# A hybrid decoder layer on eight cores: the mixer cut into a front and a back, and the residual tails of one block laid over the front of the next

## The chip, the cores and the metric

One Trainium2 chip, all 8 of its cores. The batch has 8 sequences and each core works on one of them, with the same program and no exchange between cores. The metric is the device time of the slowest core in microseconds (us). Before the change it is 3293.74 us, the median of three runs (3289.65 to 3295.96).

## What is computed

A sequence of 4096 tokens (16 learned meta tokens are put in front and dropped at the end) goes through one layer of width 1024. Cut to what matters here:

```python
h = layer_norm(concat([meta, x]), ln_in_g, ln_in_b)          # LN-in
proj = h @ w_in + b_in                                       # 1024 -> 2320
o_s = sliding_window_gqa(q_s, k_s, v_s, sinks)               # SWA: 8 heads, window 128, ALiBi, meta keys
o_g = rms_norm(chunked_gla(q_g, k_g, v_g, log_g)) * silu(r_g)  # GLA: gated linear attention, a state carried on
h = layer_norm(ALPHA * h + concat([o_s, o_g]) @ w_out, ln1_g, ln1_b)       # LN1
h = layer_norm(ALPHA * h + swiglu(h, w_gate, w_up, w_down), ln2_g, ln2_b)  # LN2; hidden width 2816
```

Every token's row passes three layer norms. The GLA state goes from chunk to chunk, so the mixer (the projection, SWA and GLA) runs in the order of the sequence; the feed-forward part (FFN) of a block depends on that block alone.

## The kernel before

**Blocks and tiles.** A core takes its 4096 tokens in 8 blocks of 512, and a block in 4 tiles of 128 tokens. All work on a block falls into four generators, which yield after each small unit so that the host code can weave them into one program:

- `mixer_head(b)`, 63 units. For each tile, `ln_in_tile` loads x into one of two buffers XS0, XS1 and normalizes it (statistics on VectorE, L385 to L388; rsqrt and scaling on ScalarE, L390 to L396; times gain on VectorE, L398; plus bias on GpSimd, L400), and `transpose_tile` turns it into HT0 with TensorE (L421), half of the result moved by ScalarE (L428) and half by VectorE (L431). That is 8 units. `m_qk` makes SWA's v, q and k in 11 units. Then `merge(m_gla, m_swa)` alternates 28 GLA units (7 per tile) with 16 SWA units (4 per tile); the last 12 are GLA alone.
- `ffn(b)`, 44 units: 22 pairs of gate and up projections (L437 with WGU; each writes two of the PSUM banks PB4 to PB7), then 22 steps of the down projection (L766), which accumulates in PB4 to PB7. The gated product is kept in AT, the sum with the residual in H.
- `post_f(b)`: LN2 on the four tiles of H and their store to `out` (queued on GpSimd), and, since the residual of the next mixer needs LN-in of x once more, LN-in of tiles 0 and 1 of the next block into XT, which is AT0 to AT7 read as float32. Tiles 2 and 3 of that residual are still in XS0 and XS1. It goes phase by phase over its 6 tiles: statistics (`ln_a`), rsqrt (`ln_b`), scaling on ScalarE (`ln_n`, L798), times gain on VectorE (`ln_g`, L802), plus bias on GpSimd (`ln_bias`, L805). That is 27 units.
- `tails(b)`, not a generator: the output projection of the mixer with W_OUT into all eight PSUM banks, the residual sum on VectorE (L858), LN1 in the same phases, and the transposes of H into HT1, which FFN reads.

**What sets the order.** Each engine has one queue and works it in program order; waits are on semaphores of the engine or transfer that made the data. `Prog.op` only adds the waits. So the order on each engine is the order in which the host code calls the generators:

```python
interleave(mixer_head(0), None, [casts(), casts_more(), post_f(-1)])
tails(-1)
for b in range(nblk):
    gm = mixer_head(b + 1) if b + 1 < nblk else None
    interleave(gm, ffn(b), [post_f(b)])
    if b + 1 < nblk:
        tails(b)
```

`interleave` takes one mixer unit, then FFN units until the share of FFN done is that of the mixer units over 0.62 x 63 (so FFN is through after 40 of 63 units), and from then one unit of `post_f` after each mixer unit; what is left is put behind. `casts` copies the FFN weights to DRAM in bfloat16 through GpSimd's DMA queue, once, during block 0.

A tile in GLA goes: VG projection, gate, cumulated gate, q and k projections (8 small VectorE operations, L594 and L597), scores, output and state (L612 to L634, with the RMS sum on TensorE, L629), output gate `mrg` (L437, then ScalarE L644 and VectorE L647, L650, which writes OGT). The end of `mrg` of tile 3 is the end of the mixer of a block on TensorE.

Of the kernel before, what the change touches and what calls it, by code (L numbers as in the profile page):

```python
# [7 lines left out]
F32 = mybir.dt.float32  # L8
# [187 lines left out]
def _build(nblk, debug=False, stage=99):  # L196
# [25 lines left out]
    with ExitStack() as es:  # L222
# [86 lines left out]
        def bl(*names):  # L309
            return [B[n] for n in names]  # L310
# [46 lines left out]
        def casts_more():  # L357
            return iter(())
# [160 lines left out]

        def mixer_head(b):  # L520
            def tick():
# [5 lines left out]
            for j in range(4):  # L527
# [266 lines left out]
        def ln_c(L, lb):  # L794
            pass
# [10 lines left out]

        XTB = [bl("AT0", "AT1", "AT2", "AT3"), bl("AT4", "AT5", "AT6", "AT7")]

        def post_f(b):
# [33 lines left out]
        def tails(b):  # L843
            XA = [(XT[0], XTB[0]), (XT[1], XTB[1]), (XS[0][:, :], bl("XS0")), (XS[1][:, :], bl("XS1"))]
            for j in range(4):
                tc = slice(j * 128, (j + 1) * 128)
                for hf in range(2):
                    cs = slice(hf * 512, (hf + 1) * 512)
                    pbi = 2 * j + hf
                    P.op("pe", lambda e, tc=tc, cs=cs, pbi=pbi: mm_group(e, PB[pbi][:, :],  # L850
                         [((OST[:, kk, tc] if kk < 4 else OGT[:, kk - 4, tc]), W_OUT[:, kk, cs]) for kk in range(8)]),
                         reads=bl(f"OST{j}", f"OGT{j}", "W_OUT"), writes=bl(f"PB{pbi}"))
            for j in range(4):
                xs, xb = XA[j]
                for hf in range(2):
                    cs = slice(hf * 512, (hf + 1) * 512)
                    pbi = 2 * j + hf
                    P.op("dve", lambda e, j=j, cs=cs, pbi=pbi, xs=xs: e.scalar_tensor_tensor(  # L858
                        out=H[:, j, cs], in0=xs[:, cs], scalar=ALPHA, in1=PB[pbi][:, :], op0=ALU.mult, op1=ALU.add),
                        reads=xb + bl(f"PB{pbi}"), writes=bl(f"H{j}"))  # L860
            items = [(H[:, j, :], bl(f"H{j}"), 2) for j in range(4)]
            stats = [ln_a(t, tb) for (t, tb, gi) in items]
            for (L, lb) in stats:
                ln_b(L, lb)
            for (L, lb) in stats:
                ln_c(L, lb)
            for (t, tb, gi), (L, lb) in zip(items, stats):
                ln_n(t, tb, L, lb)
            for (t, tb, gi) in items:
                ln_g(t, tb, gi)  # L870
            for (t, tb, gi) in items:
                ln_bias(t, tb, gi)
            for j in range(4):
# [8 lines left out]

        NM_UNITS = 63.0
        F_FRAC = 0.62

# [6 lines left out]

        def interleave(gm, gf, extras):
            nm = nf = 0
            fl = gf is not None
            el = [True] * len(extras)
            if gm is not None:
                for _ in gm:
                    nm += 1
                    while fl and nf / 44.0 <= nm / (F_FRAC * NM_UNITS):  # L900
                        fl = step(gf)
                        nf += 1
                    if not fl:
                        for i, g in enumerate(extras):
                            if el[i]:
                                el[i] = step(g)
                                if el[i] and getattr(g, "double", False):
                                    el[i] = step(g)
            while fl:
                fl = step(gf)  # L910
            for i, g in enumerate(extras):
                while el[i]:
                    el[i] = step(g)
# [38 lines left out]
```

How the kernel before makes its waits and increments, by code:

```python
                def f(e):  # L126
                    for waits, fn, inc in self.q[name]:
                        for t in waits:
                            e.wait_ge(t.sem, t.val)
                        if fn is not None:
                            ins = fn(e)
                            ins.then_inc(inc[0], inc[1])
```

## Time and profile before

| | |
|---|---|
| median of 3 runs | 3293.74 us |
| the profiled execution's own time | 3290.54 us |
| its span on the slowest core (core 2) | 3289.0 us |
| spans of the eight cores | 3273.2 to 3289.0 us |
| granted TensorE clock, mean over the span | 0.812 to 0.814 of full |
| busy share: TensorE, VectorE, ScalarE, GpSimd | 68%, 36%, 26%, 16% |
| DMA, mean rate | 64 GB/s |

The profile is of one execution on the slowest core. "PE" is TensorE's matmuls, "PEld" its weight loads, DVE is VectorE, ACT ScalarE, POOL GpSimd. "PEclk" is the clock that TensorE was granted as a share of 2.4 GHz: 1.00 is that level, 0.50 the other one, 1.2 GHz, and a value between is a mean over a stretch that had both. No engine and no queue is full over the whole span, so the end is set by chains of waits inside each stage. The work repeats with a period of 368.6 us from block 1 on.

### The profile page before, as it was taken

What the parts mean: (1) busy time and instruction counts of PE and PEld (TensorE: products, weight loads), DVE (VectorE), ACT (ScalarE), POOL (GpSimd) and SP (SyncE); (2) the same over time, 40 slices, a digit from 0 to 9 for tenths busy, and PEclk for the clock granted to TensorE, in tenths of its full rate; (3) what the DMA queues carried; (4) which work ended last, traced back from release to release, by engine and by line L of the source; (5) the groups of instructions that cost most, each with busy time, mean ns of one, the idle gap of its engine ahead of it and who ended that gap; (6) DMA issues with size and microseconds to landing.
All of it is one profiled execution on the core that took longest, in us unless ns stands there. A gap on an engine that the chain in (4) does not pass through costs nothing.

```text
span 3289.0 us, 36040 instructions; the slowest of 8 cores (3273.2 to 3289.0 us)
## 1 busy us (share of the span) xinstructions
PE 2236.3 (68%) x11766; PEld 1135.3 (35%) x11766; DVE 1191.6 (36%) x1944; ACT 869.0 (26%) x1560; POOL 509.8 (16%) x345
## 2 busy tenths in 40 slices
PE   0131665987579865986579765986579765987585
PEld 0020342443334342443334343433334333433331
DVE  0120325224532345224532445324532445224532
ACT  0120223223332233223232233223332233223211
POOL 0033302011310122011310122011310122011301
PEclk9965667997789867997789877996789877996797
DMA  7067602220122102220122102210132102320042
GB/s 132 26 70 72 83 1 77 85 67 23 45 96 84 52 26 77 95 59 20 45 96 85 51 26 77 100 58 17 45 102 81 49 26 77 100 58 29 26 138 86
DMA packets 120549, 210.88 MB, mean 64 GB/s; under 512 B 55944, under 2 KB 62105, under 8 KB 120367
## 3 DMA queue, kind: packets, MB, share of 16 engines
q1 hardware_dynamic: 61938, 167.64, 15.9%
q0 software_dynamic: 58432, 40.93, 7.8%
q8 instruction: 102, 1.67, 0.2%
q14 instruction: 77, 0.63, 0.1%
HBM read 215.91 MB, written 34.08 MB: 76 GB/s over the span
## 4 chain that ended last, share of the span: by engine, by line
PE 58%; DVE 11%; ACT 9%; issue 8%; DMA 7%; POOL 5%; DVEq 0%; ACTq 0%; SPq 0%; POOLq 0%
PE PB L437 34%; PE PB L766 10%; DMA wgu_s<-w_ffn_gate 3%; PE PB L629 2%; POOL XS L400 2%; PE PB L421 2%; POOL H L805 2%; DMA BCOL<-b_in 1%; PE PB L569 1%; ACT GB L644 1%; PE PB L727 1%; PE PB L730 1%; DVE OGT L650 1%; PE PB L720 1%; PE PB L723 1%
## 5 line engine op out<-in xcount | busy, mean ns | idle before, releaser
L437 PE MATMUL PB<-HT,WGU 128*128 128x512 bf16 x2816 | 665.4, 395 | 19.0 <-DVE VS L526 8.6
L437 PEld LDWEIGHTS PB<-HT,WGU 128*128 128x128 bf16 x2816 | 277.9, 101 | 389.1 <-issue 106.5
L437 PE MATMUL PB<-HT,W_IN 128*64 128x128 bf16 (+3 forms) x3776 | 400.5, 274 | 8.7 <-DVE OST L735 7.5
L766 PE MATMUL PB<-WD,AT 128*128 128x512 bf16 x1408 | 368.7, 409 | 9.1 <-DVE H L773 2.7
L437 PEld LDWEIGHTS PB<-HT,W_IN 128*64 128x64 bf16 (+2 forms) x3776 | 296.4, 122 | 134.6 <-issue 75.5
L703 POOL TENSOR_TENSOR PT<-PT,MCUR 128x512 bf16<-128x512 bf16 x64 | 74.1, 1159 | 1410.1 <-ACT PT L702 1410.1
L752 DVE SCALAR_TENSOR_TENSOR SGF<-SGF,PB 128x512 f32<-128x512 f32 x176 | 121.0, 687 | 458.4 <-ACT SGF L751 458.4
L805 POOL TENSOR_TENSOR H<-H,LNC 128x1024 f32<-128x1024 f32 x64 | 178.4, 2802 | 686.9 <-DVE H L802 686.5
L734 DVE RECIPROCAL RDEN<-PB 128x256 f32<-128x256 f32 x64 | 112.5, 1757 | 298.6 <-PE PB L730 298.5
L766 PEld LDWEIGHTS PB<-WD,AT 128*128 128x128 bf16 x1408 | 135.5, 104 | 202.2 <-issue 85.8
L421 PE MATMUL PB<-IDENT,XS 128*128 128x128 f32 x256 | 55.8, 391 | 206.2 <-POOL XS L400 206.2
L751 ACT ACTIVATE SGF<-PB 128x512 f32<-128x512 f32 x176 | 105.1, 597 | 313.4 <-PE PB L437 298.6
L421 PE MATMUL PB<-IDENT,H 128*128 128x128 f32 x256 | 61.9, 423 | 151.7 <-POOL H L805 151.5
L400 POOL TENSOR_TENSOR XS<-XS,LNC 128x1024 f32<-128x1024 f32 (+1 forms) x33 | 77.4, 2347 | 523.4 <-DVE XS L398 523.3
L437 PE MATMUL PB<-W_IN,HT 128*128 128x128 bf16 (+2 forms) x768 | 123.0, 319 | 35.6 <-DVE OGT L650 30.7
L629 PE MATMUL PB<-SQ,ONESF 128*128 128x512 f32 x64 | 65.4, 1126 | 104.5 <-ACT SQ L628 104.5
L754 DVE SCALAR_TENSOR_TENSOR AT<-SGF,PB 128x512 bf16<-128x512 f32 x176 | 121.0, 688 | 38.7 <-PE PB L437 31.8
L802 DVE TENSOR_TENSOR H<-H,LNC 128x1024 f32<-128x1024 f32 x64 | 123.5, 1963 | 19.9 <-ACT H L798 19.9
L720 PE MATMUL PB<-PT,VS 128*64 128x256 bf16 x128 | 41.6, 325 | 130.5 <-POOL PT L703 72.5
L702 ACT ACTIVATE PT<-PB 128x512 bf16<-128x512 f32 x64 | 38.2, 597 | 319.1 <-PE PB L693 305.5
L421 PEld LDWEIGHTS PB<-IDENT,XS 128*128 128x128 f32 x256 | 45.7, 205 | 218.9 <-issue 217.8
L421 PEld LDWEIGHTS PB<-IDENT,H 128*128 128x128 f32 x256 | 50.1, 223 | 164.3 <-issue 164.3
(144 smaller groups left out, 2684.4 us busy)
## 6 DMA issues: line engine op xcount, KB each, us to landing
WGU<-wgu_s SPq DMA_DIRECT2D x176, 512.0 KB, 3.4
WD<-wd_s SPq DMA_DIRECT2D x176, 256.0 KB, 2.6
XS<-x SPq DMA_DIRECT2D x32, 512.0 KB, 4.6
out<-H POOLq DMA_DIRECT2D x32, 512.0 KB, 3.0
AT<-x SPq DMA_DIRECT2D x16, 512.0 KB, 5.4
wgu_s<-w_ffn_gate POOLq DMA_DIRECT2D x22, 256.0 KB, 5.5
wgu_s<-w_ffn_up POOLq DMA_DIRECT2D x22, 256.0 KB, 5.0
wd_s<-w_ffn_down POOLq DMA_DIRECT2D x22, 256.0 KB, 9.1
```

The lines of the kernel that those rows point to most:

```text
L400: P.op("pool", lambda e: e.tensor_tensor(out=dst, in0=dst, in1=LNC[0:np_, gi + 1, :], op=ALU.add), reads=wb + bl("LNC"), writes=wb)
L421: i = e.transpose(out=PB[pb][:, k * 128:(k + 1) * 128], in_=src[:, kk * 128:(kk + 1) * 128], identity=IDENT[:])
L437: i = e.matmul(out_ap, lhsT=l, rhs=r, start=(idx == 0), stop=(idx == n - 1))
L629: P.op("pe", lambda e: e.matmul(PB[0][:, :], lhsT=ONESF[:, :], rhs=SQ[:, :], start=True, stop=True), reads=bl("SQ", "CONST"), writes=bl("P ...
L720: e.matmul(o, lhsT=VS[:, j + 1, k * 64:(k + 1) * 64], rhs=ptc[:, :, hf, :], start=True, stop=False)
L734: P.op("dve", lambda e: e.reciprocal(out=RDEN[:, 0:256], in_=PB[3][:, 256:512]), reads=bl("PB3"), writes=bl("RDEN"))
L751: P.op("act", lambda e, pg=pg: e.activation(out=SGF[:], in_=PB[pg][:, :], func=AF.Tanh, scale=0.5), reads=bl(f"PB{pg}"), writes=bl("SGF"))
L752: P.op("dve", lambda e, pg=pg: e.scalar_tensor_tensor(out=SGF[:], in0=SGF[:], scalar=1.0, in1=PB[pg][:, :], op0=ALU.add, op1=ALU.mult), re ...
L754: P.op("dve", lambda e, fc=fc, pu=pu: e.scalar_tensor_tensor(out=AT[:, fc, :], in0=SGF[:], scalar=0.5, in1=PB[pu][:, :], op0=ALU.mult, op1 ...
L766: i = e.matmul(PB[4 + j][:, :], lhsT=AT[:, fc, j * 128:(j + 1) * 128], rhs=WD[wb][:, sub, :], start=(fc == 0), stop=(fc == NFC - 1))
L802: P.op("dve", lambda e: e.tensor_tensor(out=t, in0=t, in1=LNC[:, gi, :], op=ALU.mult), reads=tb + bl("LNC"), writes=tb)
L805: P.op("pool", lambda e: e.tensor_tensor(out=t, in0=t, in1=LNC[:, gi + 1, :], op=ALU.add), reads=tb + bl("LNC"), writes=tb)
```

## The change

`mixer_head` is cut in two: `mixer_front` (LN-in, transposes and `m_qk`, 19 units) and `mixer_back` (GLA and SWA, 44 units). `tails` becomes a generator of 29 units, uses PB4 to PB7 alone (in two pairs of tiles), and is taken two units at a time after each unit of the front of the next block. FFN and `post_f` go with the back only; FFN is through after 31 of its 44 units. XT has four tiles (AT0 to AT15), so `post_f` normalizes 8 tiles instead of 6 (35 units instead of 27), and the residual reads XT alone. Line numbers in the changed file are 2 higher from `mixer_back` on (L802 is L804, L805 is L807).

```diff
-        XT = [AT[:, 4 * i:4 * i + 4, :].bitcast(F32).rearrange("p a b -> p (a b)") for i in range(2)]
+        XT = [AT[:, 4 * i:4 * i + 4, :].bitcast(F32).rearrange("p a b -> p (a b)") for i in range(4)]
...
-        def mixer_head(b):
+        def mixer_front(b):
...
             yield from m_qk(b)
+
+        def mixer_back(b):
             yield from merge(m_gla(b), m_swa(b))
...
             if b + 1 < nblk:
-                for j in range(2):
+                for j in range(4):
                     T = 4 * (b + 1) + j
                     P.dma("sp", XT[j], x[T * 128:(T + 1) * 128, :], writes=XTB[j])
                     items.append((XT[j], XTB[j], 0, None))
...
         def tails(b):
-            for j in range(4):
...
-                    pbi = 2 * j + hf
...
+            for pair in range(2):
+                for jj in range(2):
+                    j = 2 * pair + jj
...
+                        pbi = 4 + 2 * jj + hf
...
+                    yield 1
+                for jj in range(2):
...
+                            out=H[:, j, cs], in0=XT[j][:, cs], scalar=ALPHA, in1=PB[pbi][:, :], op0=ALU.mult, op1=ALU.add),
+                            reads=XTB[j] + bl(f"PB{pbi}"), writes=bl(f"H{j}"))
+                    yield 1
...
-                transpose_tile(H[:, j, :], bl(f"H{j}"), HT1, bl(f"HT1_{j}"), j, (2 * j, 2 * j + 1))
+                transpose_tile(H[:, j, :], bl(f"H{j}"), HT1, bl(f"HT1_{j}"), j, (4 + 2 * (j % 2), 5 + 2 * (j % 2)))
+                yield 1
...
-        NM_UNITS = 63.0
-        F_FRAC = 0.62
+        NM_UNITS = 44.0
+        F_FRAC = 0.7
...
-        interleave(mixer_head(0), None, [casts(), casts_more(), post_f(-1)])
-        tails(-1)
+        cg = casts()
+        PRINT_UNITS = [debug]
+        interleave(mixer_front(0), None, [cg], drain=False)
+        interleave(mixer_back(0), None, [cg, post_f(-1)])
         ckpt(2)
         for b in range(nblk):
-            gm = mixer_head(b + 1) if b + 1 < nblk else None
-            interleave(gm, ffn(b), [post_f(b)])
-            if b + 1 < nblk:
-                tails(b)
+            interleave(mixer_front(b + 1) if b + 1 < nblk else None, None, [tails(b - 1)], estep=2)
+            interleave(mixer_back(b + 1) if b + 1 < nblk else None, ffn(b), [post_f(b)])
```

`interleave` gained `drain` (whether what is left of the extras is put behind) and `estep` (how many units of each extra follow one mixer unit).

How this moves the instructions, at three places. First TensorE's queue at the end of a block's mixer. The first two rows are the end of the output projection (W_OUT). Before, all of it comes at once and the transposes of H follow:

```order
L437 MATMUL PB7<-W_OUT,OST 128x512 x4
L437 MATMUL PB7<-W_OUT,OGT 128x512 x4
L421 MATMUL PB0<-IDENT,H 128x128 x4
L421 MATMUL PB1<-IDENT,H 128x128 x4
L421 MATMUL PB2<-IDENT,H 128x128 x4
```

With the change, the output projection of tiles 0 and 1, then the transposes of tile 0 of the next block's x, then the output projection of tiles 2 and 3:

```order
L437 MATMUL PB7<-W_OUT,OST 128x512 x4
L437 MATMUL PB7<-W_OUT,OGT 128x512 x4
L421 MATMUL PB0<-IDENT,XS0 128x128 x4
L421 MATMUL PB1<-IDENT,XS0 128x128 x4
L437 MATMUL PB4<-W_OUT,OST 128x512 x4
L437 MATMUL PB4<-W_OUT,OGT 128x512 x4
```

So the second half of the output projection now stands behind the transposes of the next block's first tile.

Second, GpSimd's queue at the same place (names: H with LNC is the bias of LN2 or LN1, AT is XT, XS is LN-in of the front). Before:

```order
L805 TENSOR_TENSOR H<-H,LNC 128x1024
L98 DMA out<-H 128x1024
L805 TENSOR_TENSOR AT<-AT,LNC 128x1024 x2
L805 TENSOR_TENSOR H<-H,LNC 128x1024 x4
L400 TENSOR_TENSOR XS<-XS,LNC 128x1024 x4
```

With the change:

```order
L807 TENSOR_TENSOR H<-H,LNC 128x1024
L98 DMA out<-H 128x1024
L807 TENSOR_TENSOR AT<-AT,LNC 128x1024 x4
L400 TENSOR_TENSOR XS<-XS,LNC 128x1024 x4
L807 TENSOR_TENSOR H<-H,LNC 128x1024 x4
```

Four tiles of XT instead of two, and the four of the front now ahead of LN1's.

Third, VectorE's queue at the same place. Before (L802 is the gain of LN2 and of XT, L606 to L650 the last GLA tile, L858 the residual sum):

```order
L802 TENSOR_TENSOR AT<-AT,LNC 128x1024
L606 TENSOR_TENSOR AM<-PB0,MASKU 128x512
L623 TENSOR_TENSOR S32<-S32,EBL 64x512
L625 TENSOR_TENSOR S32<-S32,PB2 64x512
L634 SCALAR_TENSOR_TENSOR SQ<-PB1,BCOL,RSTD 128x512
L647 SCALAR_TENSOR_TENSOR GB<-GB,SQ 128x512
L650 SCALAR_TENSOR_TENSOR OGT<-PB3,BCOL,GB 128x128 x4
L858 SCALAR_TENSOR_TENSOR H<-AT,PB0 128x512
```

With the change, from the last operation of the mixer to the residual sum of the first tile (L862):

```order
L652 SCALAR_TENSOR_TENSOR OGT<-PB3,BCOL,GB 128x128 x4
L804 TENSOR_TENSOR H<-H,LNC 128x1024 x4
L804 TENSOR_TENSOR AT<-AT,LNC 128x1024 x4
L526 COPY VS<-VS 128x128
L385 BN_STATS LST9<-XS0 128x6
L386 BN_STATS LST9<-XS0 128x6
L387 BN_AGGR LST9<-LST9 128x2
L388 TENSOR_SCALAR LST9<-LST9 128x1
L398 TENSOR_TENSOR XS0<-XS0,LNC 128x1024
L431 CAST HT0<-PB1 128x4x128
L862 SCALAR_TENSOR_TENSOR H<-AT,PB4 128x512
```

The gains, which stood one by one among the operations of the last GLA tile, now all stand behind the mixer: eight of them, ahead of the next front's statistics and of the residual sum.

## Rows read from the trace of the kernel before

**Rows 1.** The page, busy time of the engines over the whole span:
```profile
PE 2236.3 (68%) x11766; PEld 1135.3 (35%) x11766; DVE 1191.6 (36%) x1944; ACT 869.0 (26%) x1560; POOL 509.8 (16%) x345
```
**Rows 2.** Windows of one period: start:end, length, busy time (instructions) by engine, clock, DMA
```profile
1231.30:1273.90 42.60, 21.73 (x96) 12.27 (x95) 26.00 (x39) 13.94 (x27) 12.09 (x4) 0.73 0.11 38
1273.90:1341.70 67.80, 46.26 (x192) 22.64 (x193) 27.07 (x43) 25.10 (x37) 9.40 (x4) 0.82 0.28 93
1341.70:1404.40 62.70, 62.70 (x305) 27.72 (x304) 17.16 (x26) 13.99 (x22) 0.00 (x0) 1.00 0.31 105
1404.40:1498.20 93.80, 82.35 (x430) 37.24 (x428) 23.72 (x40) 20.68 (x39) 11.32 (x10) 0.91 0.23 65
1498.20:1547.00 48.80, 30.73 (x180) 15.48 (x179) 25.84 (x55) 19.59 (x43) 6.83 (x6) 0.66 0.00 1
1547.00:1599.80 52.80, 32.74 (x266) 24.68 (x266) 28.13 (x41) 15.55 (x26) 17.21 (x10) 0.70 0.10 40
```
**Rows 3.** Timeline of TensorE: start, length, instruction, [idle before <-what ended it]
```profile
1228.63 2.67 PE L437 MATMUL PB<-HT,W_IN 128*128 128x128 bf16 x32
1261.87 1.94 PE L421 MATMUL PB<-IDENT,H 128*128 128x128 f32 x8 [15.89 <-POOL H L805]
1273.92 9.02 PE L437 MATMUL PB<-HT,WGU 128*128 128x512 bf16 x32 [1.22 <-DVE VS L526]
1282.78 1.04 PE L421 MATMUL PB<-IDENT,XS 128*128 128x128 f32 x8
```
**Rows 4.** Timeline of VectorE, the same stretch and the start of the next front:
```profile
1235.32 1.71 DVE L650 SCALAR_TENSOR_TENSOR OGT<-PB,BCOL,GB 128x128 bf16<-128x128 f32 x4
1246.15 0.69 DVE L858 SCALAR_TENSOR_TENSOR H<-XS,PB 128x512 f32<-128x512 f32 x1 [1.04 <-PE PB L437]
1256.94 8.94 DVE L802 TENSOR_TENSOR H<-H,LNC 128x1024 f32<-128x1024 f32 x4 [2.21 <-ACT H L798]
1273.58 0.69 DVE L385 BATCH_NORM_STATS2 LST<-XS 128x6 f32<-128x512 f32 x1
1278.04 1.23 DVE L398 TENSOR_TENSOR XS<-XS,LNC 128x1024 f32<-128x1024 f32 x1 [2.41 <-ACT XS L396]
1300.41 0.69 DVE L431 CAST HT<-PB 128x512 bf16<-128x512 f32 x1 [2.70 <-ACT HT L428]
```
**Rows 5.** Timeline of GpSimd, the same stretch, and the end of the program:
```profile
1258.31 12.09 POOL L805 TENSOR_TENSOR H<-H,LNC 128x1024 f32<-128x1024 f32 x4 [34.65 <-DVE H L802]
1279.41 2.36 POOL L400 TENSOR_TENSOR XS<-XS,LNC 128x1024 f32<-128x1024 f32 x1 [9.02 <-DVE XS L398]
...
3268.85 3.20 POOL L805 TENSOR_TENSOR H<-H,LNC 128x1024 f32<-128x1024 f32 x1 [155.21 <-DVE H L802]
3283.35 0.57 POOL L98 DMA_DIRECT2D out<-H  x1 [0.62 <-POOL H L805]
```
**Rows 6.** Timeline of TensorE in the front, transposes of tiles 1 and 2:
```profile
1298.26 1.94 PE L421 MATMUL PB<-IDENT,XS 128*128 128x128 f32 x8 [7.08 <-POOL XS L400]
1315.03 1.94 PE L421 MATMUL PB<-IDENT,XS 128*128 128x128 f32 x8 [7.08 <-POOL XS L400]
```
**Rows 7.** Timeline of TensorE: FFN between projections, and ten projections of block 0:
```profile
1343.50 3.62 PE L437 MATMUL PB<-HT,WGU 128*128 128x512 bf16 x16
1347.05 1.91 PE L437 MATMUL PB<-HT,W_IN 128*64 128x512 bf16 x8
...
228.66 18.11 PE L437 MATMUL PB<-HT,W_IN 128*64 128x512 bf16 x80
```
**Rows 8.** Timeline of TensorE: the two waits inside a GLA tile:
```profile
1453.38 2.04 PE L629 MATMUL PB<-SQ,ONESF 128*128 128x512 f32 x2 [3.93 <-ACT SQ L628]
1483.51 1.19 PE L452 MATMUL PB<-GB,TRI 128*128 128x256 f32 x2 [2.58 <-ACT GB L450]
```
**Rows 9.** Timeline of TensorE: first output projection of block 0, start of the last FFN:
```profile
492.87 1.03 PE L437 MATMUL PB<-W_OUT,OST 128*128 128x512 bf16 x4
3117.19 8.98 PE L437 MATMUL PB<-HT,WGU 128*128 128x512 bf16 x32 [1.25 <-DVE HT L431]
```

More of the change, by code:

```diff
@@ L805, in ln_bias @@
             P.op("pool", lambda e: e.tensor_tensor(out=t, in0=t, in1=LNC[:, gi + 1, :], op=ALU.add), reads=tb + bl("LNC"), writes=tb)
-        XTB = [bl("AT0", "AT1", "AT2", "AT3"), bl("AT4", "AT5", "AT6", "AT7")]
+        XTB = [bl(*[f"AT{4 * i + k}" for k in range(4)]) for i in range(4)]
         def post_f(b):
@@ L853, in tails @@
[L853 to L860, printed above, removed]
+            for pair in range(2):
+                for jj in range(2):
+                    j = 2 * pair + jj
+                    tc = slice(j * 128, (j + 1) * 128)
+                    for hf in range(2):
+                        cs = slice(hf * 512, (hf + 1) * 512)
+                        pbi = 4 + 2 * jj + hf
+                        P.op("pe", lambda e, tc=tc, cs=cs, pbi=pbi: mm_group(e, PB[pbi][:, :],
+                             [((OST[:, kk, tc] if kk < 4 else OGT[:, kk - 4, tc]), W_OUT[:, kk, cs]) for kk in range(8)]),
+                             reads=bl(f"OST{j}", f"OGT{j}", "W_OUT"), writes=bl(f"PB{pbi}"))
+                    yield 1
+                for jj in range(2):
+                    j = 2 * pair + jj
+                    for hf in range(2):
+                        cs = slice(hf * 512, (hf + 1) * 512)
+                        pbi = 4 + 2 * jj + hf
+                        P.op("dve", lambda e, j=j, cs=cs, pbi=pbi: e.scalar_tensor_tensor(
+                            out=H[:, j, cs], in0=XT[j][:, cs], scalar=ALPHA, in1=PB[pbi][:, :], op0=ALU.mult, op1=ALU.add),
+                            reads=XTB[j] + bl(f"PB{pbi}"), writes=bl(f"H{j}"))
+                    yield 1
@@ L861, in tails @@
             items = [(H[:, j, :], bl(f"H{j}"), 2) for j in range(4)]
-            stats = [ln_a(t, tb) for (t, tb, gi) in items]
+            stats = []
+            for (t, tb, gi) in items:
+                stats.append(ln_a(t, tb))
+                yield 1
             for (L, lb) in stats:
                 ln_b(L, lb)
-            for (L, lb) in stats:
-                ln_c(L, lb)
+            yield 1
             for (t, tb, gi), (L, lb) in zip(items, stats):
                 ln_n(t, tb, L, lb)
+                yield 1
@@ L869, in tails @@
             for (t, tb, gi) in items:
                 ln_g(t, tb, gi)
+                yield 1
             for (t, tb, gi) in items:
                 ln_bias(t, tb, gi)
+                yield 1
             for j in range(4):
@@ L876, in tails @@
                     P.dma("pool", dbg_h1[T * 128:(T + 1) * 128, :], H[:, j, :], reads=bl(f"H{j}"))
-                transpose_tile(H[:, j, :], bl(f"H{j}"), HT1, bl(f"HT1_{j}"), j, (2 * j, 2 * j + 1))
+                transpose_tile(H[:, j, :], bl(f"H{j}"), HT1, bl(f"HT1_{j}"), j, (4 + 2 * (j % 2), 5 + 2 * (j % 2)))
+                yield 1
         def run(gen):
@@ L891, in step, with interleave @@
                 return False
-        def interleave(gm, gf, extras):
+        def interleave(gm, gf, extras, drain=True, estep=1):
             nm = nf = 0
@@ L904, in interleave @@
                         for i, g in enumerate(extras):
-                            if el[i]:
-                                el[i] = step(g)
-                                if el[i] and getattr(g, "double", False):
+                            for _k in range(estep):
+                                if el[i]:
                                     el[i] = step(g)
@@ L910, in interleave @@
                 fl = step(gf)
-            for i, g in enumerate(extras):
-                while el[i]:
-                    el[i] = step(g)
-        interleave(mixer_head(0), None, [casts(), casts_more(), post_f(-1)])
-        tails(-1)
+            if drain:
+                for i, g in enumerate(extras):
+                    while el[i]:
+                        el[i] = step(g)
+            if PRINT_UNITS[0] and gm is not None:
+                print("interleave: mixer units", nm)
+        cg = casts()
+        PRINT_UNITS = [debug]
+        interleave(mixer_front(0), None, [cg], drain=False)
+        interleave(mixer_back(0), None, [cg, post_f(-1)])
         ckpt(2)
         for b in range(nblk):
-            gm = mixer_head(b + 1) if b + 1 < nblk else None
-            interleave(gm, ffn(b), [post_f(b)])
-            if b + 1 < nblk:
-                tails(b)
+            interleave(mixer_front(b + 1) if b + 1 < nblk else None, None, [tails(b - 1)], estep=2)
+            interleave(mixer_back(b + 1) if b + 1 < nblk else None, ffn(b), [post_f(b)])
         print("sbuf bytes remaining", nc.sbuf_bytes_remaining)
```

7 lines of the change are left out of this document (removed).

## The prediction

> **What bounds the kernel now.** The page comes first: TensorE is busy for 68% of the span and every other engine for less [rows 1], so no engine sets the time by its work; waits do, and they must be found stage by stage. Next, the windows of one period [rows 2]. From the end of the mixer of one block, E = 1228.63 + 2.67 = 1231.3 [rows 3], to the same point of the next block there are six stretches: the tails (42.6 us, TensorE busy 21.7), the front with FFN's gate and up projections (67.8 with LN-in, then 62.7 of q, k, v), the back's units 1 to 20 with the down projections (93.8), and the back alone, units 21 to 32 (48.8) and 33 to 44 (52.8). The reader is to see two things: TensorE is full only in the 62.7, and where it is not, the granted clock falls to 0.66 to 0.73, so what work there is runs near the lower of its two levels. In all they are 368.5 us, and TensorE idles for about 91 of them. The timelines say why: in the tails TensorE waits 15.89 us for LN1, whose last step is GpSimd's bias [rows 3]; in the front it waits 7.08 us per tile for LN-in [rows 6]; in the back alone it waits inside each GLA tile [rows 8].
>
> **The change, stretch by stretch.** Three stretches replace the six: the front with the tails (X), the back's units 1 to 32 with all of FFN (Y), units 33 to 44 alone (Z). All times in X are counted from E.
>
> *X, first part: to the transposes of the front's first tile.* TensorE does half of the output projection, then stands at these transposes until LN-in of the tile is through. VectorE ends OGT at 1235.32 + 1.71 = 1237.0, that is E + 5.7 [rows 4]. Only then come the eight gains, and GpSimd's eight biases follow each. From the first gain to the first bias is 1.4 (1256.94 to 1258.31) [rows 4, 5]. Four biases of H with their stores take 15.1 at the end of the program (3268.85 to 3283.92) [rows 5]: E + 22.2. Four biases of XT take 9.4 if alone (2.36 each) and 12.1 if VectorE works beside them (12.09 for four) [rows 5]; I take the middle, 10.8, as VectorE has two or three gains left then: E + 33.0. LN-in's own bias is one more, 2.4, and TensorE sees it some 0.3 later (a copy begins 0.2 behind the transposes, 1300.41 against 1300.20 [rows 4, 6]): E + 35.7, call it 36. The chain of statistics is hidden: it needs VectorE, which is free some 10 us sooner.
>
> *X, second part: three more tiles.* Per tile: from the transposes to the end of VectorE's copy 1300.41 + 0.69 - 1298.26 = 2.8 [rows 4, 6]; four residual sums of 0.69 = 2.8 [rows 4]; statistics to the end of the bias 1273.58 to 1281.77 = 8.2 [rows 4, 5], and 0.3: 14.1. The other half of the output projection (about 9 us, as the first 32 of FFN after a wait [rows 3]) lies beside it. Before the third of these, two `ln_a` stand in place of the sums: one takes 2.0, since four and a wait of 2.2 fill 1246.84 to 1256.94 [rows 4]. That is 3.9 for 2.8, so 15.2. Sum 43.4.
>
> *X, third part: LN1 and the projections.* Copy 2.8, v's projection 3.3 (between 2.7 [rows 3] and twice its full-clock time), VS 0.9: LN1's gains start at +7.5. From the first gain to the last bias it was 1256.94 to 1270.40, with 0.3 13.8 [rows 4, 5], so H's last transposes come at +21.3 and take 1.04 [rows 3], then four projections of 18.11 / 10 = 1.8 [rows 7]: +29.6. The other six projections lie beside LN1. Sum X = 36 + 43.4 + 29.6 = 109. Bounds: 104 (XT's biases alone, half-covered `ln_a`) and 117 (each tile as long as in the front before, 1315.03 - 1298.26 = 16.8 [rows 6]).
>
> *Y.* Units 1 to 20 took 93.8 with the down projections [rows 2]. The gate and up projections come in: 22 x 3.55 (1347.05 - 1343.50) = 78.1 [rows 7]. Units 21 to 32 took 48.8 alone, of which TensorE worked 30.7 at a clock of 0.66 [rows 2]. With FFN steps between them I count that work as 22.5 (between 30.7 x 0.66 = 20.3 and 30.7) and the waits that no step covers, since no FFN unit stands inside a mixer unit: 3.93 + 2.58 [rows 8]. That is 29. Sum 201. Bounds: 190, if the gate and up steps fill the 11.5 us that TensorE idled in the 93.8; and 221, if the 48.8 stay whole. I take it nearer the lower end, because units 1 to 20, which had an FFN step of about 2 us each, idled only 12%. FFN's DMA is as large as before and is prefetched in the front; no cost.
>
> *Z.* Units 33 to 44 stay alone: 52.8 [rows 2]. Eight `ln_a` of 2.0 come in there where gains and biases go out; VectorE waits for TensorE more than that in a GLA tile, so I leave it at 52.8, within 50 and 57.
>
> *One period:* 109 + 201 + 53 = 363 against 368.5, a gain of 5.5.
>
> *The ends.* In the first period `post_f(-1)` is through before E: OGT at 5.7, the statistics to the bias 8.2, and 0.3 make 14.2, say 15.5 with a copy ahead of them, in place of 36, so 20.5 more are gained. Block 0's back gets four tiles of XT among its units; the front lost two; +4 (0 to 8). The last tails have no front beside them but still stand behind `post_f`: XT's second bias is at about E + 27, the sums and the second half of the projection end at E + 37, and from the last sum to FFN it was 27.1 (1246.84 to 1273.92) [rows 3, 4]: 64 in place of 42.6, +21.4. What lies ahead of 492.87 and behind 3117.19 [rows 9] stays.
>
> *Sum.* Seven periods gain 7 x 5.5 = 38.5; 20.5 more in the first, 4 and 21.4 lost: -33.6, call it 33. The profiled execution took 3290.5 us, 1.5 over its span and 3.2 below the median shown. It becomes 3257.5; against the median, 3261.
>
> **A rule weighed.** The trace shows VectorE and GpSimd slowing each other: four gains and four biases take 1256.94 to 1270.40 = 13.5, against 4 x (1.23 + 2.36) = 14.4 one after the other [rows 4, 5]. So they nearly exclude each other, and 0.9 is shared. The Trainium skill (SBUF — State Buffer, section Who interferes with whom) makes it an exclusive lock on a shared port pair, held for a whole instruction. By it, eight pairs would take 28.7 and the four stores' 4.8 could cover nothing: X's first part would be 42 in place of 36, and the sum about 3297. I keep the measured pairs.
>
> **Rivals.**
> - *The vector queue makes X long (slower).* VectorE takes LN-in, residual sums and LN1's statistics in one order, and each copy of a front tile waits for TensorE. The price is the cycle of the front before, 16.8 per tile, in place of 14.1 to 15.2 [rows 6], and 38 or more for the first part: X = 38 + 50.4 + 29.6 = 118. Seven periods lose 9 each, and the last tails 2: 3261 + 65 = 3326. It decides from X = 114 on. For it: none of LN-in is ahead any more, the first tile stands behind eight gains. Against it: in the front before, FFN's two VectorE operations and ScalarE's table loads are in the 16.8, and here they are not.
> - *The back is filled better (much faster).* Y = 190: 11 per period more, 3261 - 77 = 3184. For it: a unit now has 5 us of FFN beside it and not 2. Against it: the waits of rows 8 lie inside one unit. The Trainium skill (Perfetto Trace Analysis, section Optimization Strategy) says that interleaving stretches with different limits may improve performance, which would speak for this rival; it gives no size.
> - *It only moves the wait (no change).* The waits of FFN's units 21 to 32 go (20 us), and the idle start of X, 29 us after the first half of the projection, eats them: with Y = 206 the period is 368 and only the ends remain, 3261 + 35 = 3296. For it: TensorE cannot pass the transposes that stand in its queue, so the tails are overlapped with the front only from E + 36 on, and LN1 starts as late as E + 87. Then the change overlaps less than it says.
>
> **How the numbers follow.** My forecast, 3230 to 3290, has 0.43; slower by the vector queue 0.28; better filled 0.17; moved only 0.12. A measurement of this kernel tells some 0.2% (6.6 us) from no change. Faster by more than that: nearly all of the forecast (0.39) and the better filled back, 0.56; within it: 0.04 of the forecast and 0.09 of the moved wait, 0.13; slower: the vector queue and 0.03 of the moved wait, 0.31. The range reaches the centres of the better filled back and of the vector queue, with some 2 in 10 beyond: 3185 to 3335. The time is that of the likeliest, 3261 us.
>
> **What would show it.** After a block's `mrg`: half of the output projection, then one idle of 26 to 32 us on TensorE that ends with L400; three transposes of XS some 14 to 15 apart; the first transposes of H about 14 behind v's projection; GpSimd's L807 of XT back to back just ahead of L400. A period of 361 to 366, with FFN's last step about 195 behind the front's end. Wrong: an idle above 35 there or tiles 17 apart (the vector queue), or the stretch from front to the last down step below 193 (better filled). A higher busy share of TensorE alone would show nothing.

## The result, and the profile after

The changed kernel takes 3314.04 us (median of 9 runs) where the kernel before, on the same chip, takes 3295.43 (10 runs): 1.0061 times as long, 95% interval 1.0048 to 1.0074. That is slower by 0.6%, where 3261 and faster was forecast. (In every comparison some runs were disturbed and took some per cent longer; medians here may hold a few of them, the ratios hold none.)

The profiled execution of the changed kernel took 3309.67 us, with a span of 3308.0 on the slowest core (core 5). The page's busy times beside [rows 1]:

```profile
PE 2162.9 (65%) x11766; PEld 1105.9 (33%) x11766; DVE 1315.9 (40%) x2024; ACT 853.6 (26%) x1596; POOL 552.3 (17%) x361
...
L421 PE MATMUL PB<-IDENT,XS 128*128 128x128 f32 x256 | 56.0, 391 | 462.9 <-POOL XS L400 435.9
...
L804 DVE TENSOR_TENSOR H<-H,LNC 128x1024 f32<-128x1024 f32 x64 | 145.5, 2334 | 4.4 <-ACT H L800 4.4
L804 DVE TENSOR_TENSOR AT<-AT,LNC 128x1024 f32<-128x1024 f32 x32 | 112.6, 3570 | 0.0
```

TensorE's share falls, and VectorE's busy time rises by 124 us. Part of that is waiting, since the record of an instruction that is held up runs on while it waits. The last three lines are groups of the costliest instructions (count, busy time, mean ns of one, idle time ahead of them and what ended it). A gain of LN on an XT tile takes VectorE 3.57 us, where [rows 4] has 1.23 for one that runs alone. And TensorE now loses 436 us ahead of the transposes of XS to GpSimd's bias of LN-in. On the page before, that was 206:

```profile
L421 PE MATMUL PB<-IDENT,XS 128*128 128x128 f32 x256 | 55.8, 391 | 206.2 <-POOL XS L400 206.2
```

One period in windows, to stand beside [rows 2]. E, the end of `mrg`, is 1211.57 + 3.62 = 1215.2 and then 1587.2; X is the first two lines, Y the third, Z the fourth:

```profile
1215.20:1256.20 41.00, 7.30 (x33) 3.05 (x31) 30.49 (x19) 13.07 (x17) 25.03 (x13) 0.62 0.13 52
1256.20:1328.10 71.90, 40.88 (x208) 24.09 (x208) 35.45 (x52) 23.27 (x45) 19.11 (x7) 0.73 0.09 30
1328.10:1532.90 204.80, 184.69 (x961) 84.36 (x960) 68.69 (x112) 50.52 (x87) 18.11 (x16) 0.94 0.29 96
1532.90:1587.20 54.30, 32.96 (x266) 24.44 (x266) 29.20 (x68) 19.15 (x49) 0.00 (x0) 0.69 0.00 1
```

The period is 372.0 us (371.3 in the mean of the six); it was 368.5, and 363 was forecast. The back with FFN does what was meant: TensorE is busy for 185 of Y's 205 us at a clock of 0.94, and the stretch in which units 21 to 32 stood alone is gone. X gives the gain back. TensorE works 7.3 us in its first 41.0:

```profile
1211.57 3.62 PE L437 MATMUL PB<-HT,W_IN 128*128 128x128 bf16 x32
1214.98 1.45 PE L437 MATMUL PB<-W_OUT,OST 128*128 128x512 bf16 x4
...
1256.18 1.94 PE L421 MATMUL PB<-IDENT,XS 128*128 128x128 f32 x8 [33.70 <-POOL XS L400]
1259.72 1.86 PE L437 MATMUL PB<-W_OUT,OST 128*128 128x512 bf16 x4 [1.61 <-DVE H L862]
...
1270.22 1.06 PE L421 MATMUL PB<-IDENT,XS 128*128 128x128 f32 x8 [1.52 <-POOL XS L400]
1283.56 1.94 PE L421 MATMUL PB<-IDENT,XS 128*128 128x128 f32 x8 [12.28 <-POOL XS L400]
1298.80 1.94 PE L421 MATMUL PB<-IDENT,XS 128*128 128x128 f32 x8 [13.30 <-POOL XS L400]
```

This is TensorE's timeline across X. First comes half of the output projection, then 33.70 us of idle that ends with L400; [rows 3] had 15.89 at LN1 in this place. What the idle is made of stands on VectorE and GpSimd:

```profile
1219.21 1.71 DVE L652 SCALAR_TENSOR_TENSOR OGT<-PB,BCOL,GB 128x128 bf16<-128x128 f32 x4
1220.85 9.24 DVE L804 TENSOR_TENSOR H<-H,LNC 128x1024 f32<-128x1024 f32 x4
1230.01 14.18 DVE L804 TENSOR_TENSOR AT<-AT,LNC 128x1024 f32<-128x1024 f32 x4
1244.12 2.32 DVE L526 COPY VS<-VS 128x128 bf16<-128x128 bf16 x1
1246.37 0.68 DVE L385 BATCH_NORM_STATS2 LST<-XS 128x6 f32<-128x512 f32 x1
...
1252.11 1.23 DVE L398 TENSOR_TENSOR XS<-XS,LNC 128x1024 f32<-128x1024 f32 x1 [3.69 <-ACT XS L396]
```

```profile
1230.21 2.35 POOL L807 TENSOR_TENSOR H<-H,LNC 128x1024 f32<-128x1024 f32 x1
1233.18 0.57 POOL L98 DMA_DIRECT2D out<-H  x1 [0.62 <-POOL H L807]
1233.77 2.35 POOL L807 TENSOR_TENSOR H<-H,LNC 128x1024 f32<-128x1024 f32 x1
...
1237.33 4.64 POOL L807 TENSOR_TENSOR AT<-AT,LNC 128x1024 f32<-128x1024 f32 x2
1243.21 5.49 POOL L807 TENSOR_TENSOR AT<-AT,LNC 128x1024 f32<-128x1024 f32 x2 [1.24 <-DVE AT L804]
1253.48 2.34 POOL L400 TENSOR_TENSOR XS<-XS,LNC 128x1024 f32<-128x1024 f32 x1 [4.78 <-DVE XS L398]
```

GpSimd is through with XT at 1248.70, E + 33.5, almost where the forecast put it (33.0). But then it waits 4.78 us for VectorE. VectorE took 23.3 us for its eight gains (1220.85 to 1244.19), was held in a tiny copy for 2.32, and began the statistics of LN-in only at E + 31.2. From there to the transposes it is 9.8 us.

**Where the 19 us of span came from** (3289.0 to 3308.0): the startup to the first output projection +6.3 (492.87 [rows 9] to 499.13), the seven periods -7.9 together (the first one gains some 24, each of the other six loses about 3), the last tails +26.8 (3072.98 to 3142.37, 69.4 in place of 42.6), and from the last FFN's start to the end -6.2 (165.6 in place of 171.8).

The first period shows what the new order does when nothing is left over, as `post_f(-1)` is through before E: its first transposes come 15.7 us after the start of the output projection, and the period is 345.8 where the kernel before has 369.7. From the second period on the first transposes come at 41.2 to 41.4.

### The profile page after: what moved, and what is told of

Same layout as the page of the kernel before. It is cut to its first block, busy times and chain, and to the rows that moved or that the text cites. A ratio compares the mean times of both kernels' runs of the same rounds, so it can differ in the third digit from the quotient of the medians.

```text
span 3308.0 us, 36051 instructions; the slowest of 8 cores (3291.6 to 3308.0 us)
## 1 busy us (share of the span) xinstructions
PE 2162.9 (65%) x11766; PEld 1105.9 (33%) x11766; DVE 1315.9 (40%) x2024; ACT 853.6 (26%) x1596; POOL 552.3 (17%) x361
## 4 chain that ended last, share of the span: by engine, by line
PE 54%; DVE 15%; ACT 10%; issue 8%; DMA 8%; POOL 4%; DVEq 0%; ACTq 0%; SPq 0%; POOLq 0%
PE PB L437 30%; PE PB L768 10%; DMA wgu_s<-w_ffn_gate 4%; DVE AT L804 3%; POOL XS L400 2%; PE PB L421 2%; PE PB L631 2%; POOL H L807 1%; DMA BCOL<-b_in 1%; ACT L450 1%; ACT XS L396 1%; DVE H L804 1%; ACT GB L646 1%; DVE XS L398 1%; PE PB L571 1%
## 5 line engine op out<-in xcount | busy, mean ns | idle before, releaser
L437 PE MATMUL PB<-HT,WGU 128*128 128x512 bf16 x2816 | 651.5, 389 | 10.1 <-DVE AT L756 3.2
L437 PE MATMUL PB<-HT,W_IN 128*64 128x128 bf16 (+3 forms) x3776 | 381.4, 268 | 4.2 <-DVE OST L737 2.9
L437 PEld LDWEIGHTS PB<-HT,W_IN 128*64 128x64 bf16 (+2 forms) x3776 | 289.5, 118 | 110.9 <-issue 39.2
L807 POOL TENSOR_TENSOR H<-H,LNC 128x1024 f32<-128x1024 f32 x64 | 179.6, 2821 | 710.7 <-DVE H L804 710.1
L400 POOL TENSOR_TENSOR XS<-XS,LNC 128x1024 f32<-128x1024 f32 (+1 forms) x33 | 77.3, 2341 | 507.4 <-DVE XS L398 507.4
L437 PE MATMUL PB<-W_IN,HT 128*128 128x128 bf16 (+2 forms) x768 | 124.8, 331 | 44.3 <-DVE OGT L652 32.6
L804 DVE TENSOR_TENSOR H<-H,LNC 128x1024 f32<-128x1024 f32 x64 | 145.5, 2334 | 4.4 <-ACT H L800 4.4
L756 DVE SCALAR_TENSOR_TENSOR AT<-SGF,PB 128x512 bf16<-128x512 f32 x176 | 121.1, 688 | 37.9 <-PE PB L437 29.6
L431 DVE CAST HT<-PB 128x512 bf16<-128x512 f32 x64 | 44.2, 690 | 189.5 <-PE PB L421 124.8
L804 DVE TENSOR_TENSOR AT<-AT,LNC 128x1024 f32<-128x1024 f32 x32 | 112.6, 3570 | 0.0
```

The costliest lines, as they stand in the source:

```text
L400: P.op("pool", lambda e: e.tensor_tensor(out=dst, in0=dst, in1=LNC[0:np_, gi + 1, :], op=ALU.add), reads=wb + bl("LNC"), writes=wb)
L437: i = e.matmul(out_ap, lhsT=l, rhs=r, start=(idx == 0), stop=(idx == n - 1))
L756: P.op("dve", lambda e, fc=fc, pu=pu: e.scalar_tensor_tensor(out=AT[:, fc, :], in0=SGF[:], scalar=0.5, in1=PB[pu][:, :], op0=ALU.mult, op1 ...
L804: P.op("dve", lambda e: e.tensor_tensor(out=t, in0=t, in1=LNC[:, gi, :], op=ALU.mult), reads=tb + bl("LNC"), writes=tb)
L807: P.op("pool", lambda e: e.tensor_tensor(out=t, in0=t, in1=LNC[:, gi + 1, :], op=ALU.add), reads=tb + bl("LNC"), writes=tb)
```

## The experiments

All are built on the changed kernel unless the text says otherwise. The theory is that X's start is long because eight gains on VectorE, slowed by GpSimd's biases, stand ahead of the statistics of LN-in. The rivals are that GpSimd's queue alone holds the front, or that the overlap itself does not work. From here on the start is counted from the first matmul of the output projection, 0.2 us ahead of E; so counted, the changed kernel has 41.2. Times of two versions are compared by their ratios to the kernel before.

**1. No overlap.** The tails whole ahead of the front.

```diff
-            interleave(mixer_front(b + 1) if b + 1 < nblk else None, None, [tails(b - 1)], estep=2)
+            run(tails(b - 1))
+            interleave(mixer_front(b + 1) if b + 1 < nblk else None, None, [])
```

> The tails of a block run whole ahead of the next front, as before the change, and all else stays as in the change. It prices the overlap itself. If the overlap works: from the mixer's end to FFN's start is the 69.4 us of the last tails, which had no front beside them, plus the front alone, four tiles of about 11 us and 22 us of projections, so some 135 instead of 113 us per period: 3430 to 3470. If tails and front only stand in each other's way: within 20 us of the change, 3295 to 3335.

3450.11 us in the faster of two runs, with spans of 3426.9 to 3448.3 over the cores. That is some 136 us more than the change, in one run, but far above the differences between runs. So the overlap works.

**2. `post_f` twice as fast in the back**, two of its units after each mixer unit (`estep=2` in the interleave of the back), so that its gains and biases lie among GLA's units.

> Two units of post_f after each back unit instead of one, so that 28 of its 35 units are laid among the last 14 units of the back and only seven biases are left behind the mixer. Theory D (the drain of post_f behind the mixer's end holds back the next front; from the end of the mixer to the first transposes of XS it is 41.0 us): this falls to 24 to 28, the back alone grows by up to 5, a period is 360 to 365 and the time 3235 to 3275. Theory W (the eight gains and biases cost the same wherever they stand): the back alone grows by what the drain loses, 3300 to 3320. Theory B (the loss lies in the back, where FFN now is): 3300 to 3320, with the 204.8 us of the back with FFN unchanged.

3271.2 us; ratio to the kernel before 0.9925 (0.99 to 0.995), so some 45 less than the change. In one period the start falls from 41.2 to 17.3, but Z grows from 54.3 to 69.5, where the expectation had up to 5 more. The gains now sit in the GLA tile; VectorE and TensorE there:

```profile
1236.67 3.65 DVE L804 TENSOR_TENSOR AT<-AT,LNC 128x1024 f32<-128x1024 f32 x1
1240.25 3.10 DVE L625 TENSOR_TENSOR S<-S,EBL 64x512 f32<-64x512 f32 x1
```

```profile
1245.72 2.04 PE L631 MATMUL PB<-SQ,ONESF 128*128 128x512 f32 x2 [8.94 <-ACT SQ L630]
```

GLA's state update stands behind them, and TensorE waits 8.94 us where the changed kernel waits 2.29 at this place. Two thirds of what X gains goes to Z.

**3. `post_f`'s biases on VectorE.** Its queue gets eight more instructions; GpSimd keeps the stores.

```diff
-                ln_bias(t, tb, gi)
+                P.op("dve", lambda e, t=t, gi=gi: e.tensor_tensor(out=t, in0=t, in1=LNC[:, gi + 1, :], op=ALU.add),
+                     reads=tb + bl("LNC"), writes=tb)
```

> The biases of post_f move from GpSimd to VectorE; the stores stay in GpSimd's queue. Theory D with the two engines shutting each other out as its cause: eight gains and eight biases take VectorE 16 x 1.23 = 19.7 us instead of the 23.4 that eight gains alone took beside GpSimd, the copy behind them 0.2 instead of 2.3, so the first transposes come 35 us after the mixer's end instead of 41.0: 3270 to 3285. If the two engines do not hinder each other: 16 x 1.23 against 8 x 1.23 makes VectorE later, 3320 to 3350. Theory B: 3305 to 3320.

3258.36 us, ratio 0.99 (0.988 to 0.992): some 53 less than the change, a larger gain than was expected. VectorE across the same place:

```profile
1221.13 4.62 DVE L804 TENSOR_TENSOR H<-H,LNC 128x1024 f32<-128x1024 f32 x4
1225.67 4.62 DVE L804 TENSOR_TENSOR AT<-AT,LNC 128x1024 f32<-128x1024 f32 x4
1230.21 4.62 DVE L839 TENSOR_TENSOR H<-H,LNC 128x1024 f32<-128x1024 f32 x4
1234.75 4.62 DVE L839 TENSOR_TENSOR AT<-AT,LNC 128x1024 f32<-128x1024 f32 x4
1239.30 0.19 DVE L526 COPY VS<-VS 128x128 bf16<-128x128 bf16 x1
```

VectorE does sixteen such instructions in 18.2 us, where it needed 23.3 for eight beside GpSimd. The start is 34.0. So twice the work on the engine that bounds this stretch made it shorter.

**4. Both together**, in two measurements; the numbers are those of the second.

> Two units of post_f per back unit and its biases on VectorE, the two edits that each beat the change. If they act on different parts (one on how many units are left, the other on VectorE and GpSimd shutting each other out): the back alone, which grew to 70 us with two units and GpSimd's biases, stays near 60, the first transposes come some 20 us after the mixer's end, a period is near 353 and the time 3195 to 3230. If both only remove the same wait: 3245 to 3270, as each by itself.

> post_f's biases on VectorE and two units of post_f after each mixer unit, taken again for its time. Both act on the same wait, so 3245 to 3270, no better than either alone by more than 10 us; if they added up it would be 3195 to 3230.

3266.26 us, ratio 0.9913 (0.9889 to 0.9938): no better than either. Both shorten the same wait: the start is 26.0 and Z 63.0, together 89, where experiment 2 has 87 and experiment 3 has 87.

**5. The rest of `post_f` carried into the next front**, ahead of the tails, four units after each front unit, first with its biases on GpSimd, then on VectorE. The second version's edit of the biases is that of experiment 3.

```diff
-            interleave(mixer_front(b + 1) if b + 1 < nblk else None, None, [tails(b - 1)], estep=2)
-            interleave(mixer_back(b + 1) if b + 1 < nblk else None, ffn(b), [post_f(b)])
+            interleave(mixer_front(b + 1) if b + 1 < nblk else None, None, [rest(pf, tails(b - 1))], estep=4)
+            pf = post_f(b)
+            interleave(mixer_back(b + 1) if b + 1 < nblk else None, ffn(b), [pf], drain=b + 1 >= nblk)
```

> What is left of post_f is not put behind the back but carried into the next front, ahead of the tails, four units after each front unit; the front's first tile now stands ahead of the gains. Theory D (order): the first transposes come 15.6 us after the mixer's end, as in the first period, where nothing was left over, instead of 41.0; the gains fill VectorE's waits between tiles, which are 7 us per tile, and some 8 us of it come back as longer tiles: a period falls by 10 to 17, 3200 to 3255. Theory W (the eight gains and biases are on the path wherever they stand, with VectorE and GpSimd shutting each other out): the tiles grow by all that the first part loses, 3290 to 3320.

> The rest of post_f carried into the front and its biases on VectorE. If the front's tile chain leaves VectorE idle for 7 us per tile, sixteen operations of 1.23 = 19.7 us fit between the tiles: the first transposes 15.6 us after the mixer's end, the tiles 14 to 17 us, a period near 350 to 355: 3190 to 3235. If VectorE's order makes each tile wait for what is laid between: tiles of 20 us and no gain over the biases on VectorE alone, 3255 to 3280.

3283.16 us, ratio 0.9987 (0.9962 to 1.0011), and 3261.69, ratio 0.992 (0.9886 to 0.9953). The first lies between what the two theories expected, the second in the range of no gain over the biases alone. The first transposes no longer wait for `post_f`, but from them to the back it is then 92.4 us (1231.86 to 1324.23) in the first and 90.0 (1227.83 to 1317.78) in the second, where the changed kernel takes 71.9. The front's tiles stand 15.5 to 19.6 apart in the first, where the changed kernel has 13.3 to 15.2. So most of the work is moved, not hidden.

**6. Four XT tiles in the kernel before.**

> The kernel before with one part of the change alone: XT has four tiles and the residual reads XT for all four, so post_f has 35 units of which 24 find a place beside the mixer. It prices the two tiles more. Theory W: two gains and two biases in each of seven blocks on the path, 2 x 3.6 us: 3335 to 3350. Theory D: the tails wait for the drained biases of XT, some 7 us per block or more: 3340 to 3400. If the two tiles are hidden: 3290 to 3300.

3400.89 us, ratio 1.0336 (1.0311 to 1.0361). Two more tiles in `post_f`, which the change needs too, cost some 110 us in the old order, at the upper end of what was expected. A period grows by 13.7 us. Of these, 5.3 are at the tails, where LN1's wait, 15.89 in [rows 3], becomes 21.15; some 8 are in units 21 to 32, which take 56.9 us in place of 48.8. Why those grow was not taken apart. The changed order takes the same two tiles with a loss of 0.6%.

**7. The statistics ahead of the gains.** This tests the wait of 4.78 us by itself. The load, statistics, rsqrt and scaling of the front's first tile are issued in `post_f` ahead of its gains; its own gain and bias stay.

```diff
+            if pre:
+                P.dma("sp", xs[:], x[T0 * 128:(T0 + 1) * 128, :], writes=xb)
+                Lx, lbx = ln_a(xs, xb)
...
+            if pre:
+                ln_b(Lx, lbx)
...
+            if pre:
+                ln_n(xs[:, :], xb, Lx, lbx)
             for (t, tb, gi, j) in items:
                 ln_g(t, tb, gi)
```

> The change, but the load, the statistics, the rsqrt and ScalarE's scaling of the front's first tile are issued inside post_f, ahead of its gains; only its gain and bias stay where they were. Nothing is left out. In the change the first transposes come 41.0 us after the mixer's end, GpSimd's last XT bias ends at 33.5. If the prediction's first part failed because the chain of statistics stood behind the eight gains (theory S): the first transposes come at 36 to 38, the period falls by 3 to 5 us and the time by 20 to 35 us, to about 3280 to 3293. If GpSimd's queue is what holds the front anyway (theory G: the statistics would have been in its shadow), the first transposes stay at 40 to 41 and the time at 3305 to 3320.

The output projection starts at 1217.7 and the first transposes come at 1255.4, 37.7 later, where the changed kernel has 41.2 (1214.98 to 1256.18): as the theory said. GpSimd's timeline shows what is late next:

```profile
1246.16 6.57 POOL L813 TENSOR_TENSOR AT<-AT,LNC 128x1024 f32<-128x1024 f32 x2 [1.24 <-DVE AT L810]
1252.69 2.33 POOL L414 TENSOR_TENSOR XS<-XS,LNC 128x1024 f32<-128x1024 f32 x1
```

The wait of 4.78 is gone; the bias of LN-in now follows XT's last one at once. XT's last two biases take 1.1 longer (6.57 for 5.49), as LN-in's gain now stands beside them. The time is 3300.86 us, ratio 1.002 (0.9993 to 1.0048). That is some 13 less than the change, with intervals that just touch, and not the 20 to 35 expected. The second tile is 1.3 longer (15.3 for 14.0), since ScalarE's load of the activation tables fell to it:

```profile
1263.02 1.28 ACT L390 ACT_TABLE_LOAD   x1 [5.86 <-DVE LST L388]
```

**8. Experiments 3 and 7 together.**

> The same, and post_f's biases on VectorE instead of GpSimd. With these biases alone on VectorE the first transposes came at 34.0 (gains and biases 18.2 us, then the chain of statistics, 9.8 us). Theory S: without the chain the transposes come at 27 to 29, the period is 355 to 357, the time 3215 to 3230. Theory G: GpSimd's queue is already empty there, so the statistics are all that is left and it should also fall; if it stays at 3250 to 3260, what the front's first tile gains is given back in the later tiles (a wait for VectorE in their statistics).

Ratio 0.9794 (0.9755 to 0.9833), which is about 3226 us; the period is 360, and the start 28.2 (core 0):

```profile
1195.40 0.81 PE L443 MATMUL PB<-W_OUT,OST 128*128 128x512 bf16 x3
...
1223.60 1.73 PE L427 MATMUL PB<-IDENT,XS 128*128 128x128 f32 x7 [21.35 <-POOL XS L414]
```

The two parts of the cause, the pairs and the statistics behind them, do more together than apart: the start is shorter by 13.0, where each alone takes off 7.2 and 3.5.

**9. All layer norm biases on VectorE, and the statistics ahead.**

```diff
-            P.op("pool", lambda e: e.tensor_tensor(out=t, in0=t, in1=LNC[:, gi + 1, :], op=ALU.add)
+            P.op("dve", lambda e: e.tensor_tensor(out=t, in0=t, in1=LNC[:, gi + 1, :], op=ALU.add)
...
-            P.op("pool", lambda e: e.tensor_tensor(out=dst, in0=dst, in1=LNC[0:np_, gi + 1, :]
+            P.op("dve", lambda e: e.tensor_tensor(out=dst, in0=dst, in1=LNC[0:np_, gi + 1, :]
```

> The statistics ahead and all layer norm biases on VectorE, those of the front's tiles and of the tails too. GpSimd keeps only the masks of the sliding window and the stores. A front tile's chain then has one 1.2 us add on VectorE in place of 2.3 us on GpSimd and a hand-over: 1 to 1.5 us less per tile, 4 to 5 per period; the tails' four gains and biases take 8 x 1.2 = 9.4 in place of 13.5. If both are on the path: another 50 to 65 us less than with the statistics ahead and post_f's biases on VectorE, 3155 to 3180. If only the front's tiles are: 3185 to 3200. If VectorE becomes the bound there (its copies of the transposes wait behind the adds): 3215 to 3240.

3133.61 us, ratio 0.9513 (0.9479 to 0.9546): 4.9% faster than the kernel before and the best version here. One period in windows, against those of the change:

```profile
1135.40:1162.50 27.10, 7.05 (x35) 3.02 (x32) 22.87 (x25) 11.33 (x14) 2.19 (x4) 0.67 0.20 77
1162.50:1233.50 71.00, 42.82 (x209) 24.83 (x210) 39.36 (x59) 24.52 (x46) 0.00 (x0) 0.72 0.09 30
1233.50:1436.10 202.60, 182.78 (x961) 84.03 (x960) 68.98 (x112) 50.65 (x87) 18.11 (x16) 0.95 0.30 97
1436.10:1489.30 53.20, 31.95 (x266) 23.63 (x266) 30.64 (x71) 19.74 (x52) 0.00 (x0) 0.71 0.00 1
```

X's first part is 27.1 instead of 41.0, the period 353.9. The time is below the 3155 to 3180 expected because of the startup, which the expectation did not have: it is 54 us shorter (the first mixer's end at 444.9 instead of 499.1). The largest wait of TensorE in the back of block 0 of the changed kernel says where (total us, times, longest):

```profile
PE PB L722 <- POOL PT L705: 69.6, 2, 66.5
```

The sliding window's first mask, on GpSimd, stands behind the issue of FFN's weight casts; those, in the queue's order, stand behind the first biases of LN-in. GpSimd in the changed kernel:

```profile
163.05 2.34 POOL L400 TENSOR_TENSOR XS<-XS,LNC 128x1024 f32<-128x1024 f32 x1 [21.64 <-DVE XS L398]
165.33 0.90 POOL L98 DMA_DIRECT2D wgu_s<-w_ffn_gate  x1
...
321.31 1.16 POOL L705 TENSOR_TENSOR PT<-PT,MCUR 128x512 bf16<-128x512 bf16 x1
```

Without these biases GpSimd issues the first cast at 3.83 in place of 165.33, and the wait for the mask is not among TensorE's larger ones any more. TensorE's four waits ahead of the front's transposes fall too, from 60.1 us to 32.6; its first wait of the program, for LN-in of the meta tokens, grows from 141.7 to 188.0.

**10. The same biases in the kernel before.**

> The kernel before the change, with all layer norm biases on VectorE and nothing else changed. It is to stand beside the changed kernel with all biases on VectorE and the statistics ahead (3133.6 us). There the first mixer's end came at 444.9 instead of 499.1, as the first block's biases no longer stood on GpSimd behind the issue of the weight casts; here too about 50 us of the startup should go (492.9 to about 440). Per period LN1's four gains and biases should take 9.4 in place of 13.5 and each of the four front tiles 1 to 1.5 us less: 8 to 10 us less, 55 to 80 in all. Theory that the split pays once its start is short: 3145 to 3190, slower than 3133.6. Theory that the split is worth nothing and all of the gain is the biases': 3135 or less.

3170.2 us, ratio 0.9629 (0.9614 to 0.9643); the first mixer ends at 440.8, and the period is 361.7 (799.6 to 1161.3). So the biases alone are worth 3.7%, and with a short start the new order (four XT tiles, split and statistics ahead) is worth 37 us on top. The split as such does not lose; its start does.

## Why the prediction was wrong

**The step that failed** is in X's first part: "The chain of statistics is hidden: it needs VectorE, which is free some 10 us sooner." It was not free that much sooner. The term allowed for VectorE to run ahead of GpSimd through its eight gains; in the trace each XT gain takes 3.57, which is 1.23 + 2.34, a gain and a whole bias. VectorE's last gain ended 4.5 us ahead of GpSimd's last bias (1244.19 against 1248.70), and the held copy behind it left 2.3. The statistics, the scaling and the gain of LN-in then took 7.1 (1246.37 to 1253.48), and 4.78 of that came on top: 41.0 in place of 36. Experiment 7 shows this wait by itself (the start falls by 3.5 once the statistics are ahead). Experiment 3 shows why VectorE was late: without the biases beside them, sixteen instructions take less than eight did.

This step is 5.0 of the 9.0 us by which the period was missed, and it decided the direction. With 36 in its place the six full periods would be 30 us shorter and the change some 11 us faster than the kernel before (19 - 30), which is still only a third of the 33 forecast. Y and Z, below, were mis-sized by nearly as much.

**The rule weighed** came nearer in the number, with 42 for the first part where the trace has 41.0 and 3297 for the sum, but in part by luck. As the prediction priced it, the stores could cover nothing, so GpSimd's last bias would have ended at E + 39.2 (5.7 + 28.7 + 4.8). It ended at E + 33.5, close to the 33.0 of the pairs as chosen, because VectorE's gains ran between the biases of H, in the 1.2 us in which GpSimd issues a store (1232.56 to 1233.77). What the rule missed there, the statistics made up. The exclusion itself is in the trace: a gain of XT lasts as long as a gain and a bias. The Trainium skill (SBUF — State Buffer, section Who interferes with whom) has the two engines exclude each other, and the trace agrees, with 3.57 us. What the prediction did not draw from it is who else pays: the engine that waits cannot go on to its next work, here the copy and the statistics.

**The other terms.** The three tiles took 42.6 (43.4 forecast), 14.0, 13.3 and 15.2 apart, and LN1 with the projections 29.3 (29.6): right. Y was 204.8 (201) and Z 54.3 (52.8), inside their bounds and both on the long side. Of Y's 3.8, TensorE's idle time has 2.1 (20.1, where the terms held 11.5 + 6.5) and its work 1.7. Z holds eight `ln_a` that were costed at nothing, and a wait of 2.43 in it ends with a step of the same layer norms on ScalarE (L793). The first period was 345.8 (342.5), the startup +6.3 (+4), the last tails 69.4 (64), the last FFN's end -6.2 (0). Over the six full periods the start accounts for some 30 us of the 52 by which the span missed, and Y and Z for some 24; the other terms nearly cancel.

Three slips in the working change little: TensorE's idle time in a period adds up to 92.0 and not 91; the clock is 0.82 and 0.91 in two of the stretches that are not full [rows 2], so not all of them fall to 0.66 to 0.73; and 2.8, 3.3 and 0.9 make 7.0, not 7.5, to LN1's gains (6.9 in the trace).

**The rivals.** "The vector queue makes X long" had the place right, the first part (38 or more; 41.0), and the rest wrong: it wanted X = 118 with tiles of 16.8 and decided from 114 on; X was 112.9 with tiles of 13.3 to 15.2. "It only moves the wait" is nearest in mechanism: units 21 to 32 are filled, and the idle start of X takes that back and a little more. The price of 3296 that it named needed one more term, that of VectorE's queue. The better filled back (Y = 190) did not come: Y is at least 199 in every full period of every version that has the split.

**The signs named beforehand.** An idle of 26 to 32 was forecast and one above 35 was to speak for the vector queue; 33.70 lies between. The biases of XT were to stand back to back just ahead of L400; the gap of 4.78 between them and L400 was the telltale.

What stays open: why Y and Z are longer than their terms. No experiment was made on them.

## What to carry to other kernels

Before an order is changed to overlap two stages, look at what stands at the head of the new stage in each engine's own queue: here 23 us of leftover VectorE work stood ahead of the one chain that TensorE waited for. The period that had none of it was 24 us shorter than before; with it, the period was 3 us longer. Moving such work elsewhere gives only part of this back, as experiments 2 and 5 show. Elementwise work on GpSimd was no free help for VectorE here, where each instruction read two tiles of SBUF and wrote one: cost such pairs as one sequence, and try the second engine's share on the first. And a small instruction that waits in GpSimd's queue holds up whatever is issued behind it, here the DMA casts of the startup, far from the place where it runs.

## What the runs showed of the hardware

- A gain and a bias side by side on VectorE and GpSimd run one after the other: 3.57 us for a gain beside a bias, 1.16 in a row of four without one (4.62), 2.34 for the bias. With both on VectorE the pair takes 2.3 us (16 instructions in 18.2, experiment 3).
- The exclusion reaches small instructions as well: the copy of a 128x128 bf16 tile took 2.32 us beside a bias of GpSimd and 0.19 without one.
- GLA's 64x512 state update took 3.10 us beside such a bias (experiment 2), and 0.67 in the mean of the changed kernel, where no bias stands beside it.
- The activation table load of 1.28 us did not vanish when the chain that held it was moved; it fell to the next chain in ScalarE's order (experiment 7).
